# Hybrid decoder layer on eight cores: where the last three-head outputs, the residual and the output weights lie, and where their projection stands

## Chip, cores and metric

The kernel runs on the 8 cores of one Trainium2 chip, each with the same program and its own slice of the sequence. The metric is device time in microseconds of the slowest core. Engines: PE (TensorE, with PEld for its weight loads), DVE (VectorE), ACT (ScalarE), POOL (GpSimd), and SP, which issues most of the DMAs.

## What is computed

One decoder layer on x of 2048 tokens by 1024 channels. From the reference, cut to what matters here:

```
h    = rmsnorm(x, norm_w)
proj = h @ w_in                        # gq gk gv gz | gb ga | dq dk dv dz
q, k, v = silu(causal_conv4(gq, gk, gv))
q, k = l2norm(q), l2norm(k)
o_a  = gated_delta_rule(q, k, v, g, beta)       # 4 heads x 128, recurrent
o_a  = rmsnorm(o_a, gdn_norm_w) * silu(gz)
o_b  = diff_attention(dq, dk, dv, slopes, lam)  # 4 heads x 128, causal
o_b  = rmsnorm(o_b, diff_norm_w) * (1 - lam_init) * silu(dz)
out  = rmsnorm(x + concat(o_a, o_b) @ w_out, final_norm_w)
```

## The kernel before

Each core owns 256 tokens (two tiles of 128), the last ones of its input, and computes everything earlier that these need: the keys and values of all 2048 positions and the whole recurrence up to its own tokens. Input x is normalised, transposed and kept in SBUF as two f16 parts, `xTh` and `xTl`; every weight of a projection is scaled and split in the same way into `W` (four slots, eight weights of 128 columns for each of four heads). A projection is three f16 matmuls per 128 channels (high by high, high by low, low by high). The recurrence of a head goes over 16 chunks of 128 tokens, three steps each on PE: s1 is the product KS of the state S with the chunk's keys, s2 the triangular factor's product with Rt (its copy on ACT is `vn`), s3 the update of S. For the last two chunks, which the core owns, s1 also multiplies the queries (`OO`, line 1154, scaled by ACT into `o1r`) and s3 adds the second half of the output (line 1185). Between them `y` and `z2` invert the triangular blocks of the next groups.

Attention of the core's two query tiles runs beside it: `sc` (scores), `ex` (exponentials), `prg` (the difference of the two maps), `pt` (transposes), `pv` (the product with v). A head's two outputs go through DRAM (`o_scr`) for heads 0 to 2 and stay in SBUF (`osb`) for head 3. At the end the output projection is done in two parts: `oa` for the three earlier heads of both groups (18 matmuls of 512 columns for each half row of each tile, 72 in all, line 1253) and `ob` for head 3 (6 for each, 24 in all). Ahead of them `oin` loads the earlier heads' outputs, `on` (lines 1887 to 1894) scales their rows, `ota` transposes them; `obn` and `otb` do this for head 3. `wol` loads the eight blocks of the output weights, `wo` splits them (ACT high, DVE low); `xin` loads the residual. After `ob`, ACT sums squares, POOL takes the inverse norm, DVE scales, SP stores.

Where things lie: the earlier heads' outputs (`early`) in `kkv`, the tile of keys and values of the attention, so that `oin` waits until all scores are done (line 930); the residual (`xr`) in `A`, the tile of the recurrence's masks, so that `xin` waits for the last of its readers; the output weights' staging is the one tile `wst`, so that each load waits for the split of the one before.

What sets the order: nothing is scheduled by the hardware. `schedule` (line 272) gives each step a position from tables of numbers (`LAG`, `OFFSETS`, `CHAINS`, ...), sorts them, and `SHIFT` moves kinds on an engine; each engine then runs its own steps in this order and waits on semaphores. A step that waits holds up everything behind it on its engine, DMA issues on SP too.

The lines that matter most:

```
954   pe.wait_ge(pre_in, 16 * PRE)
...
1150  pe.wait_ge(state, (NT - 1) * h + i)
1151  if i >= FIRST:
1152      c = i - FIRST
1153      wait(pe, oc_s, OT * h + c)
1154      pe.matmul(OO, Cq[:, c * P:(c + 1) * P], S[:], start=True, stop=True).then_inc(os_mm, 1)
...
1156      pe.wait_ge(o1_sb, OT * h + c + 1)
1157  pe.matmul(KS, ck(h, i), S[:], start=True, stop=True).then_inc(ks_mm, 1)
```

Of the kernel before, what the change touches and what calls it, by code (L numbers as in the profile page):

```python
# [75 lines left out]
def key_groups(t):  # L76
# [18 lines left out]
DIFF = (None, (78.417, 139.498), (152.308, 215.972), (230.273, 283.793))
CHAINS = ((58.813, 119.325), (122.524, 189.245), (192.684, 259.055), (259.405, 323.18))
SCORES = (2.982, 2.809, 0.852, 1.866)
FIRST_WEIGHTS = (-0.739, -0.6, 3.365, 8.917)
LAG = {"gb_y": 0.486, "gb_gram": 4.905, "x_load": 1.519, "x_norm": 0.664, "x_step": 1.463, "ba": 1.839, "gates": 2.447,
       "w_load": 0.33, "w": 2.2, "tap": 0.612, "tap_step": 0.4, "silu": 2.5, "gb": -3.053, "gbm": 0.256, "gram": 1.33,  # L100
       "grama": 0.816, "gdump": 1.769, "gread": 5.055, "tv": 2.743, "sub": 4.203, "tput": 16.554, "tget": 21.423, "oq":
       4.089, "e2": 1.497, "gq": 4.809, "expand": 2.214, "ofin": 1.907, "sc": 1.0, "map": 4.133, "ex": 4.322, "pr":
       10.192, "prg": 11.623, "prg_step": 0.64, "pt": 14.3, "pt_step": 0.643, "pv": 17.799, "pvf": 19.095, "wol":
       -0.881, "oin": 6.604, "on": 1.025, "ota": 1.065, "oa": 5.961, "oa_step": 2.908, "obn": 1.456, "w_low": 0.93,
       "wo": 1.979, "wo_step": 2.304, "x_first": -3.0, "gates_gram": 7.2, "gates_gb": 5.826, "gram_step": 2.51,
       "gate_step": 1.0, "lam_in": 3.501, "full": 0.5}
SHIFT = {"tensor": {"s2": 0.152, "s1": 0.215},
         "scalar": {"prg": -1.27},
         "vector": {"convb": 0.175},
         "gpsimd": {"sub": 9.368, "gram": 2.117},  # L110
         "sync": {"xq": -0.034}}


OFFSETS = {("ba", 2): 0.79, ("ba", 3): 2.064, ("gbm", 1, 1): 1.818, ("gram", 0, 2): 0.775, ("grama", 0, 0): -0.258,
# [4 lines left out]
           -0.661, ("w_low", 20, 1): -1.628, ("w_low", 22, 1): -1.989, ("w_low", 9, 1): -0.622, ("xa", 0): -12.207, ("y",  # L119
           0, 3, 0): -0.127, ("y", 2, 1, 1): -1.894, ("y", 2, 2, 2): 0.685, ("y", 2, 3, 0): -0.482}  # L120
# [147 lines left out]
WEIGHT_AT = {key: n for n, key in enumerate(WEIGHTS)}  # L268

def schedule():
# [94 lines left out]
    x_read = ends_of[H - 1]["dv", 1]  # L367
    wol_at = max(x_read + LAG["wol"], staged_at + 0.1)
# [3 lines left out]
    oin_at = base + LAG["map"] + LAG["ex"] + LAG["oin"]  # L372
    last_y = max(pos for pos, step in PLANS[H - 1] if step[0] == "y")
    oa_at = max(oin_at + LAG["oa"], last_y + LAG["oa"], wol_at + LAG["wo_step"] * KT)
    add(oin_at, "oin")
    add(last_y + 1, "xin")
    for u in range(OT):
        add(oin_at + LAG["on"] + u, "on", u)
        for side in range(2):
            add(oin_at + LAG["on"] + u + LAG["ota"] + 0.3 * side, "ota", u, side)  # L380
        for half in range(2):
            add(oa_at + LAG["oa_step"] * (2 * u + half), "oa", u, half)
    ob_at = 0
# [147 lines left out]
def build(nc, x_d, w_d, wba_d, conv_d, wout, norm_w, a_log, dt_bias, gdn_norm_w, lambda_q1, lambda_k1, lambda_q2,  # L531
# [3 lines left out]
    with ctx:  # L535
# [3 lines left out]
        def sem(name):  # L539
# [98 lines left out]
        early = kkv[:, 0:OT * 2 * (H - 1) * P].rearrange("p (u n) -> p u n", u=OT)  # L638
        xr = flat[:, 0:2 * D].rearrange("p (u n) -> p u n", u=2)
# [42 lines left out]
        wo_land, wo_hi, wo_lo = sem("wo_land"), sem("wo_hi"), sem("wo_lo")  # L682
        f_row, f_x, f_o, f_st = sem("f_row"), sem("f_x"), sem("f_o"), sem("f_st")
# [115 lines left out]
        PRE, CONST, LATE, KEYS = 4, 4, 11, 2  # L799
# [6 lines left out]
        def _(sp):  # L806
# [18 lines left out]
            for kind, *a in ORDER["sync"]:  # L825
# [96 lines left out]
                elif kind == "wol":  # L922
# [1168 lines left out]
```

## Time and profile before

| | |
|---|---|
| median of 3 runs | 785.17 us (782.17 to 786.37) |
| the profiled execution | 780.14 us; span of its slowest core (5) 778.3 us |
| spans of the eight cores | 772.6 to 778.3 us |
| busy: PE, PEld, DVE, ACT, POOL | 687.8 (88%), 483.9, 467.7 (60%), 334.2, 214.6 us |
| matmuls | 6997 |
| DMA | 46082 packets, 48.86 MB, mean 63 GB/s |
| mean granted clock, core 5 | 0.962 of 2.4 GHz |

A row of the timeline reads: start, duration, engine, line, operation, out<-in, shape, count, and in brackets the idle time of the engine just before it and what ended it. Matmuls on PE overlap, so the distance of their starts is their rate. A clock of 0.5 is the lower of TensorE's two levels, 1.2 GHz.

### The profile page before, as it was taken

Reading aid. Unit: us, or ns where it says so; the run is one execution under the profiler, and the core shown is the slowest. Engines: PE = TensorE matmul, PEld = TensorE weight load, DVE = VectorE, ACT = ScalarE, POOL = GpSimd, SP = SyncE. Lnnn points to the kernel's source line nnn. Section 1 sums busy time; section 2 is a strip of 40 time slices with the busy share of each in tenths; the row PEclk is TensorE's granted clock in tenths of the full one; section 3 lists DMA queues with packets and bytes.
Section 4 is the critical chain, followed back from the end, with each engine's and each line's share of the span. In section 5 each row is a group of like instructions: output and inputs, shape, how many; then the busy total and the mean of one; then the engine's idle time right before and its main releaser. Section 6 shows DMA issues by size and latency. Waiting matters only on the chain. (4 is left out here: it accounts for less than half of the span.)

```text
span 778.3 us, 17991 instructions; the slowest of 8 cores (772.6 to 778.3 us)
## 1 busy us (share of the span) xinstructions
PE 687.8 (88%) x6997; PEld 483.9 (62%) x6997; DVE 467.7 (60%) x1137; ACT 334.2 (43%) x775; POOL 214.6 (28%) x473
## 2 busy tenths in 40 slices
PE   1898889899899989999899999999997899868786
PEld 1866565576555755796576566975674586666552
DVE  2698584466977752745776743558854643546634
ACT  3665351346536432452642433534633333363511
POOL 1321036263115515201136144011245360101010
PEclk9998999999999999999999999999998999978698
DMA  7444020423111221310001222111101331210201
GB/s 252 142 136 147 3 85 20 109 69 75 57 33 44 60 69 35 76 43 18 30 18 59 56 64 48 56 43 33 29 27 43 80 79 56 83 55 1 96 28 54
DMA packets 46082, 48.86 MB, mean 63 GB/s; under 512 B 29040, under 2 KB 33840, under 8 KB 45872
## 3 DMA queue, kind: packets, MB, share of 16 engines
q1 hardware_dynamic: 45424, 47.08, 21.3%
q8 instruction: 56, 0.92, 0.5%
q10 hardware_dynamic: 576, 0.65, 0.3%
q14 instruction: 26, 0.21, 0.1%
HBM read 40.60 MB, written 7.11 MB: 61 GB/s over the span
## 5 line engine op out<-in xcount | busy, mean ns | idle before, releaser
L985 PE MATMUL bank<-xTh,W 128*128 128x512 f16 (+3 forms) x944 | 284.0, 361 | 5.0 <-DVE W L1528 4.9
L985 PE MATMUL bank<-xTl,W 128*128 128x512 f16 (+3 forms) x472 | 168.8, 360 | 0.0
L985 PEld LDWEIGHTS bank<-xTh,W 128*128 128x128 f16 x944 | 92.8, 100 | 86.5 <-issue 10.7
L985 PE MATMUL bank<-W,xTh 128*128 128x128 f16 x1280 | 117.5, 221 | 0.3 <-DVE kkv L1528 0.3
L985 PE MATMUL bank<-W,xTl 128*128 128x128 f16 x640 | 112.9, 221 | 0.0
L985 PEld LDWEIGHTS bank<-W,xTh 128*128 128x128 f16 x1280 | 100.3, 99 | 7.9 <-issue 5.8
L985 PEld LDWEIGHTS bank<-xTl,W 128*128 128x128 f16 x472 | 47.0, 99 | 29.1 <-issue 1.4
L985 PEld LDWEIGHTS bank<-W,xTl 128*128 128x128 f16 x640 | 63.4, 99 | 0.0
L1999 POOL TENSOR_TENSOR TU<-TC,block 128x256 f32<-128x256 f32 x32 | 25.9, 832 | 134.7 <-PE bank L1171 130.2
L1528 DVE SCALAR_TENSOR_TENSOR W<-wst,W 128x512 f16<-128x512 f32 x60 | 43.5, 730 | 16.4 <-ACT W L1260 16.3
L1528 DVE SCALAR_TENSOR_TENSOR kkv<-bank,kkv 128x512 f16<-128x512 f32 x32 | 22.0, 689 | 43.9 <-ACT kkv L1260 43.9
L1260 ACT ACTIVATE raw<-bank 128x512 f32<-128x512 f32 (+1 forms) x36 | 20.7, 574 | 60.4 <-PE bank L985 60.1
L1977 POOL TENSOR_TENSOR prod<-A,T 64x15 f32<-64x15 f32 (+7 forms) x120 | 44.0, 366 | 9.4
L1980 POOL TENSOR_TENSOR T<-T,prod 64x15 f32<-64x15 f32 (+7 forms) x120 | 42.5, 354 | 9.4
L1180 PE MATMUL bank<-vn,kd 128*128 128x128 f32 x120 | 27.4, 312 | 18.3 <-ACT vn L1260 18.2
L1822 DVE CUSTOM_DVE_ANT_0 SC<-bank,keys 128x512 f32<-128x512 f32 (+2 forms) x64 | 38.8, 635 | 6.4 <-PE bank L1197 6.3
L1260 ACT ACTIVATE vn<-bank 128x128 f32<-128x128 f32 x64 | 17.6, 275 | 54.6 <-PE bank L1171 54.4
L1958 POOL TENSOR_TENSOR nr<-nr,nhalf 128x4 f32<-128x4 f32 x16 | 16.8, 1051 | 87.7 <-DVE nr L1732 87.7
L1260 ACT ACTIVATE W<-wst 128x1024 f16<-128x1024 f32 x30 | 31.5, 1051 | 18.9 <-DMA wst<-in_w 18.9
L1678 DVE SCALAR_TENSOR_TENSOR Cv<-raw,cw,Cv 128x512 f32<-128x512 f32 x48 | 37.8, 787 | 1.0
L1763 DVE COPY_PREDICATED TU<-level,bank 128x512 f32<-128x512 uint8 x32 | 23.3, 728 | 24.7 <-PE bank L1139 24.6
L1678 DVE SCALAR_TENSOR_TENSOR Ck<-raw,cw,Ck 128x512 f32<-128x512 f32 x48 | 37.3, 778 | 1.1
(217 smaller groups left out, 1337.3 us busy)
## 6 DMA issues: line engine op xcount, KB each, us to landing
wst<-in_w SPq DMA_DIRECT2D x30, 512.0 KB, 3.8
SC<-in_x SPq DMA_DIRECT2D x16, 512.0 KB, 4.8
A<-g_scr SPq DMA_DIRECT2D x16, 256.0 KB, 3.7
a_scr<-A SPq DMA_DIRECT2D x16, 256.0 KB, 2.2
wst<-in_w_out SPq DMA_DIRECT2D x8, 512.0 KB, 3.8
keys<-in_c_keys SPq DMA_DIRECT2D x1, 1024.0 KB, 10.5
A<-a_scr SPq DMA_DIRECT2D x64, 8.0 KB
TC<-t_scr SPq DMA_DIRECT2D x16, 64.0 KB, 4.2
```

Source lines behind the costliest of these rows:

```text
L985: mm = pe.matmul(dst, lhs, rhs, start=start, stop=stop)
L1180: pe.matmul(DS, kd[:, g % 2, j, :], vn[:], start=True, stop=True).then_inc(ds_mm, 1)
L1260: return nc.scalar.activation(out_, in_, func, **kw)
L1528: return dve.scalar_tensor_tensor(out=dst, in0=src, scalar=scale, in1=hi, op0=ALU.mult, op1=ALU.subtract)
L1678: op = dve.scalar_tensor_tensor(out=dst, in0=src, scalar=tap_w, in1=dst, op0=ALU.mult, op1=ALU.add)
L1763: dve.copy_predicated(TU[:, g % 2, :, :, :], level[:, v, :, :][:, :, None, :].to_broadcast([P, 2, GC, 64]), ZB[v % 2][:].rearrange("p (s c ...
L1822: dve.tensor_tensor_reduce(SC[:, m, cols], src[:, 0:front * P], keys[:, cols], 1.0, -3e38, ALU.add, ALU.max, sm[:, at + b:at + b + 1]).the ...
L1958: pool.tensor_tensor(nr2[:, h % 2, RT, at], nr2[:, h % 2, SSE, at], nhalf[:].to_broadcast([P, GC]), ALU.pow)\
L1977: pool.tensor_tensor(prod16[on, below, known], A16[on, below, k:k + 1].to_broadcast(shape), T16[on, k:k + 1, known].to_broadcast(shape), A ...
L1980: pool.tensor_tensor(T16[on, below, known], T16[on, below, known], prod16[on, below, known], ALU.add)\
L1999: op = pool.tensor_tensor(TU[:, g % 2, side, :, :].rearrange("p c (b j) -> p c b j", b=64 // BB), rows, mask, ALU.mult)
```

## The change

`early` and `xr` move into the four weight slots that come free last (`TAIL_WEIGHTS`: those of `q`, `gz`, `dk` and `dv` of head 3), one tile each, with a semaphore for each tile; `oin` becomes two steps and `xin` too, each waiting for the last projection that reads its slot. The output weights go through two staging tiles in turn, `wst` and `wst1` (the buffer of the convolved values, free after the last `tv`). With the earlier heads' outputs there sooner, `on`, `ota` and `oa` are put among the last recurrence chunks of head 3. `OO` gets a bank of its own (one of two that `z2` took in turn), KS is issued ahead of it and three waits go. The four loads behind `pre_in` get a semaphore each. The tables have new numbers throughout.

```diff
-DELTA = (None, (67.969, 111.101), (133.331, 178.538), (209.575, 252.241))
+DELTA = (None, (67.934, 111.093), (133.43, 179.036), (211.732, 252.686))
...
-    wol_at = max(x_read + LAG["wol"], staged_at + 0.1)
+    wol_at = max(ends_of[H - 1][last_reader((0, 1))[::2]] + LAG["wol"], staged_at + 0.1)
...
-    oin_at = base + LAG["map"] + LAG["ex"] + LAG["oin"]
-    oa_at = max(oin_at + LAG["oa"], last_y + LAG["oa"], wol_at + LAG["wo_step"] * KT)
-    add(oin_at, "oin")
-    add(last_y + 1, "xin")
+    free_at = [ends_of[H - 1][LAST_UNIT[WEIGHTS[w]][::2]] + LAG["w_load"] for w in TAIL_WEIGHTS]
     for u in range(OT):
+        add(max(free_at[u], free_at[0] + 0.01 * u) + LAG["oin"], "oin", u)
+        add(max(free_at[OT + u], free_at[OT] + 0.01 * u), "xin", u)
+    on_at = max(free_at[OT - 1] + LAG["oin"], ends_of[H - 1][last_reader((2,))[::2]] - LAG["ota"])
+    oa_at = max(on_at + LAG["oa"], wol_at + LAG["wo_step"] * KT) + LAG["oa_wo"]
...
-        early = kkv[:, 0:OT * 2 * (H - 1) * P].rearrange("p (u n) -> p u n", u=OT)
-        xr = flat[:, 0:2 * D].rearrange("p (u n) -> p u n", u=2)
+        slots = [W[:, w % NW, :, :, :].rearrange("p t k n -> p (t k n)").bitcast(F32) for w in TAIL_WEIGHTS]
+        early = [slots[u][:, 0:2 * (H - 1) * P] for u in range(OT)]
+        xr = [slots[OT + u] for u in range(OT)]
+        wo_in = (wst[:], wst1)
...
-        KS, TR, DS, OO = (RB[:, n * P:(n + 1) * P] for n in range(4))
+        KS, TR, DS = (RB[:, n * P:(n + 1) * P] for n in range(3))
+        OO = ZB[1][:, 0:P]
...
-                    wait(sp, wo_lo, k)
-                    sp.dma_start(wst[:], wout[k * P:(k + 1) * P, :]).then_inc(wo_land, 16)
+                    if k == 1:
+                        sp.wait_ge(*turn_bank(("tv", H - 1, NG - 1))[1:])
+                    wait(sp, wo_lo, k - 1)
+                    sp.dma_start(wo_in[k % 2], wout[k * P:(k + 1) * P, :]).then_inc(wo_land[k % 2], 16)
                 elif kind == "oin":
-                    sp.wait_ge(score, 10 * OT * H)
+                    (u,) = a
+                    sp.wait_ge(*pj_bank(LAST_UNIT[WEIGHTS[TAIL_WEIGHTS[u]]])[1:])
...
-            pe.wait_ge(pre_in, 16 * PRE)
+            pe.wait_ge(ident_in, 16)
...
-                    T_, Z = TU[:, g % 2, 0, :, :], ZB[v % 2]
+                    T_, Z = TU[:, g % 2, 0, :, :], ZB[0]
...
                     pe.wait_ge(state, (NT - 1) * h + i)
+                    pe.matmul(KS, ck(h, i), S[:], start=True, stop=True).then_inc(ks_mm, 1)
                     if i >= FIRST:
                         c = i - FIRST
                         wait(pe, oc_s, OT * h + c)
                         pe.matmul(OO, Cq[:, c * P:(c + 1) * P], S[:], start=True, stop=True).then_inc(os_mm, 1)
-                        pe.wait_ge(o1_sb, OT * h + c + 1)
-                    pe.matmul(KS, ck(h, i), S[:], start=True, stop=True).then_inc(ks_mm, 1)
...
-            dve.wait_ge(pre_in, 16 * PRE)
+            dve.wait_ge(nw_in, 16)
...
                         dve.wait_ge(ds_mm, (NT - 1) * h + i + 1)
-                        if i >= FIRST:
-                            dve.wait_ge(o2_mm, OT * h + i - FIRST + 1)
```

How the order moves, at three places. First SP's queue from the last weight of the projections on (L849, L877 load weights; L907, L935 the mask of `e2`; L889 to L918 store the inverted blocks; L901, L929 read them back; L927, L957 are `wol`, L936, L965 `oin`, L942, L971 `xin`). Before:

```order
L849 DMA wst<-in_w 128x1024
L907 DMA E2<-g_scr 128x256
L889 DMA t_scr<-T16 64x256
L890 DMA t_scr<-U16 64x256
L927 DMA wst<-in_w_out 128x1024
L901 DMA TC<-t_scr 128x8x16 x2
L927 DMA wst<-in_w_out 128x1024 x7
L942 DMA A<-in_x 128x1024 x2
L936 DMA kkv<-o_scr 128x384 x4
```

With the change, the same place:

```order
L877 DMA wst<-in_w 128x1024
L965 DMA W<-o_scr 128x384 x2
L935 DMA E2<-g_scr 128x256
L965 DMA W<-o_scr 128x384 x2
L917 DMA t_scr<-T16 64x256
L918 DMA t_scr<-U16 64x256
L957 DMA wst<-in_w_out 128x1024
L957 DMA Cv<-in_w_out 128x1024
L929 DMA TC<-t_scr 128x8x16 x2
```

The four loads of the earlier heads' outputs went from the end to ahead of the stores of the inverted blocks, and the output weights alternate between two tiles; further on, not shown, the two loads of x stand after the fifth and the eighth of them.

Second, PE around chunk 7 of head 3 (before: L1142 the last `z2`, L1082 transposes of keys, L1157 KS, L1171 s2, L1209 transposes of `pt`). Before:

```order
L1142 MATMUL bank<-Ys,TU 64x64 x4
L1082 MATMUL bank<-ident,Ck 128x128 x4
L1157 MATMUL bank<-S,Ck 128x128
L1171 MATMUL bank<-Rt,UF 128x128
L1209 MATMUL bank<-ident,SC 128x128 x4
```

With the change, from the end of `oa 0 1` to the start of `oa 1 0` (L1278 `oa`, L1180 KS, L1171 the last `z2`, L1111 transposes of keys, L1196 s2):

```order
L1278 MATMUL bank<-xTh 128x512
L1278 MATMUL bank<-xTl,xTh 128x512
L1278 MATMUL bank<-xTh,xTl 128x512
L1180 MATMUL bank<-S,Ck 128x128
L1171 MATMUL bank<-Ys,TU 64x64 x4
L1111 MATMUL bank<-ident,Ck 128x128 x4
L1196 MATMUL bank<-Rt,UF 128x128
L1278 MATMUL bank<-xTh 128x512
L1278 MATMUL bank<-xTl,xTh 128x512
L1278 MATMUL bank<-xTh,xTl 128x512
```

Pieces of 18 `oa` matmuls now stand here: `oa 0 0` between s1 and s2 of chunk 6, `oa 0 1` after s3 of chunk 6, `oa 1 0` after s2 of chunk 7 and `oa 1 1` after s2 of chunk 8.

Third, PE from the last `pv` to the first projection after it (L1222 `pv`, L1239 `ota`, L1154 `OO`, L1157 KS, L1171 s2, L1180 s3, L1185 the second half of the output, L1253 `oa`). Before:

```order
L1222 MATMUL bank<-kkv,SC 128x128 x48
L1239 MATMUL bank<-ident,kkv 128x128 x3
L1154 MATMUL bank<-S,Cq 128x128
L1157 MATMUL bank<-S,Ck 128x128
L1239 MATMUL bank<-ident,kkv 128x128 x3
L1171 MATMUL bank<-Rt,UF 128x128
L1180 MATMUL bank<-vn,kd 128x128
L1185 MATMUL bank<-vn,AQ 128x128
L1154 MATMUL bank<-S,Cq 128x128
L1157 MATMUL bank<-S,Ck 128x128
L1253 MATMUL bank<-xTh 128x512
```

With the change (L1247 `pv`, L1180 KS, L1184 `OO`, L1196 s2, L1205 s3, L1210 the second half of the output, L1264 `otb`, L1278 `ob`):

```order
L1247 MATMUL bank<-kkv,SC 128x128 x48
L1180 MATMUL bank<-S,Ck 128x128
L1184 MATMUL bank<-S,Cq 128x128
L1196 MATMUL bank<-Rt,UF 128x128
L1205 MATMUL bank<-vn,kd 128x128
L1210 MATMUL bank<-vn,AQ 128x128
L1180 MATMUL bank<-S,Ck 128x128
L1184 MATMUL bank<-S,Cq 128x128
L1196 MATMUL bank<-Rt,UF 128x128
L1210 MATMUL bank<-vn,AQ 128x128
L1264 MATMUL bank<-ident,osb 128x128 x2
L1278 MATMUL bank<-xTh 128x512
```

The `ota` transposes are gone from here, KS stands ahead of `OO` in both own chunks, and the first projection matmuls after the last s3 are those of `ob`.

## Rows read from the trace of the kernel before

**Rows 1.** Busy time by engine in stretches, core 5: stretch, length, PE, PEld, DVE, ACT, POOL, PEclk, DMA.

```profile
640.00:688.23 48.23, 44.71 (x570) 34.31 (x567) 21.73 (x50) 17.58 (x34) 4.19 (x6) 0.96 0.27 74
688.23:713.52 25.29, 18.02 (x185) 14.20 (x181) 13.38 (x29) 11.77 (x25) 3.38 (x8) 0.73 0.07 22
713.52:741.70 28.18, 20.80 (x163) 16.46 (x162) 18.19 (x52) 13.47 (x26) 0.00 (x0) 0.76 0.20 66
771.00:778.30 7.30, 0.00 (x0) 0.00 (x0) 3.23 (x3) 1.15 (x2) 1.03 (x3) 0.68 0.35 144
```

**Rows 2.** The chain of waits in order of time, near its end: start, us, what.

```profile
746.87 0.80 PE bank L1157 x2
747.66 4.99 PE bank L1253 x18
...
761.93 9.08 PE bank L1253 x42
```

**Rows 3.** Timeline of the start: the first norm, the first normalised tiles, the first projection.

```profile
8.91 0.55 POOL L1938 TENSOR_TENSOR xsm<-xsm,nhalf 128x1 f32<-128x1 f32 x1
...
13.65 2.48 DVE L1617 SCALAR_TENSOR_TENSOR vb<-SC,xsm,kd 128x1024 f32<-128x1024 f32 x2 [12.60 <-DMA cw<-in_conv]
...
24.02 0.27 PE L985 MATMUL bank<-xTh,W 128*128 128x128 f16 x1 [3.05 <-DVE W L1528]
```

**Rows 4.** DMA issues of the first 40 us: KB each, median us to landing.

```profile
kd<-in_norm_w ACTq DMA_DIRECT2D x1, 512.0 KB, 6.8
...
cw<-in_conv ACTq DMA_DIRECT2D x1, 24.0 KB, 11.5
```

**Rows 5.** Waits of PE, 44 to 640 us: us in total, times, longest.

```profile
PE bank L1157 <- ACT o1r L1260: 3.3, 6, 0.7
```

**Rows 6.** Timeline of SP from 600 us and of POOL.

```profile
635.54 0.45 SPq L889 DMA_DIRECT2D t_scr<-T  x1
...
651.33 36.94 SPq L927 DMA_DIRECT2D wst<-in_w_out  x7
...
661.46 2.40 POOL L1999 TENSOR_TENSOR TU<-TC,block 128x256 f32<-128x256 f32 x2 [18.18 <-PE bank L1171]
```

**Rows 7.** Timeline of PE in the last chunks.

```profile
695.54 0.80 PE L1180 MATMUL bank<-vn,kd 128*128 128x128 f32 x2 [4.76 <-ACT vn L1260]
...
736.49 1.62 PE L1239 MATMUL bank<-ident,kkv 128*128 128x128 f32 x6 [0.56 <-DVE kkv L1893]
737.90 3.62 PE L1222 MATMUL bank<-kkv,SC 128*128 128x128 f16 x48
...
747.45 0.63 PE L1253 MATMUL bank<-xTh 128*128 128x512 f16 x1
747.88 0.63 PE L1253 MATMUL bank<-xTl,xTh 128*128 128x512 f16 x1
```

**Rows 8.** Timeline of ACT before vn of chunk 6.

```profile
692.30 1.06 ACT L1260 ACTIVATE xTh<-wst 128x1024 f16<-128x1024 f32 x1 [2.02 <-DMA wst<-in_w_out]
693.26 1.97 ACT L1260 ACTIVATE SC<-SC,sm,headc 128x1920 f32<-128x1920 f32 x1
...
695.23 0.25 ACT L1260 ACTIVATE vn<-bank 128x128 f32<-128x128 f32 x1
```

**Rows 9.** Timeline of the engines after the last recurrence chunk.

```profile
753.24 0.49 PE L1185 MATMUL bank<-vn,AQ 128*128 128x128 f32 x2 [0.37 <-ACT vn L1260]
...
754.91 0.71 POOL L1938 TENSOR_TENSOR sm<-sm,nhalf 128x1 f32<-128x1 f32 x1
...
758.32 0.34 DVE L1808 SCALAR_TENSOR_TENSOR osb<-oc,sm,gz 128x128 f32<-128x128 f32 x1
...
759.81 0.35 DVE L1893 TENSOR_SCALAR osb<-osb,xsm 128x256 f32<-128x256 f32 x1
...
761.55 0.38 PE L1239 MATMUL bank<-ident,osb 128*128 128x128 f32 x2
...
762.45 0.49 DVE L1908 TENSOR_TENSOR xTl<-bank,xTh 128x128 f16<-128x128 f32 x2
```

More of the change, by code:

```diff
@@ L95 @@
[L95 to L106, printed above, removed]
[4 rows of a table added]
@@ new lines @@
+         "sync": {}}
+OFFSETS = {("ba", 12): 0.604, ("ba", 14): 0.34, ("ba", 2): 0.913, ("ba", 3): 2.064, ("full", 1, 2): 1.161, ("gate_g",):
+           0.407, ("gbm", 1, 1): 1.818, ("gq", 2): -1.444, ("gram", 0, 2): 0.775, ("gram", 2, 0): 0.581, ("grama", 1, 0):
+           -0.78, ("grama", 2, 1): -0.372, ("ota", 1, 1): 0.386, ("otb", 0): -0.492, ("pt", 3, 1, 3): -0.145, ("pv", 2, 0):
[7 rows of a table added]
+           0): 0.431, ("sc", 3, 0, 2): 0.468, ("w_low", 0, 0): -8.539, ("w_low", 0, 1): -8.735, ("w_low", 1, 0): -5.336,
+           ("w_low", 1, 1): -5.246, ("w_low", 20, 1): -1.628, ("w_low", 28, 1): -0.932, ("w_low", 3, 0): -1.024, ("w_low",
+           3, 1): -1.278, ("w_low", 8, 1): -1.793, ("w_low", 9, 0): -1.709, ("w_low", 9, 1): -0.959, ("wl", 5): 0.245,
+           ("wo", 7): -1.097, ("xa", 0): -47.234, ("xb", 0): -2.984, ("xb", 1): 0.33, ("xb", 8): 0.431, ("y", 0, 0, 0):
+           -1.094, ("y", 0, 2, 0): 0.565, ("y", 0, 3, 0): -0.579, ("y", 2, 2, 2): 0.685, ("y", 2, 3, 0): -0.862, ("z2", 0,
+           3, 0): -1.151}
@@ L268, with last_reader @@
 WEIGHT_AT = {key: n for n, key in enumerate(WEIGHTS)}
+UNIT_ORDER = [unit for _, unit in MAIN_UNITS]
+LAST_UNIT = {}
+for unit in UNIT_ORDER:
+    LAST_UNIT[weight_of(unit)] = unit
+TAIL_WEIGHTS = sorted(range(GROUPS_W * H - NW, GROUPS_W * H), key=lambda w: UNIT_ORDER.index(LAST_UNIT[WEIGHTS[w]]))
+def last_reader(groups):
+    readers = [(kind, H - 1, i) for g in groups for kind, i in (("conv", g), ("conv", NG + g), ("dk", g), ("dv", g))]
+    return max(readers, key=UNIT_ORDER.index)
 def schedule():
@@ L681, in build @@
         o_out = [sem("o_out0"), sem("o_out1")]
-        wo_land, wo_hi, wo_lo = sem("wo_land"), sem("wo_hi"), sem("wo_lo")
-        f_row, f_x, f_o, f_st = sem("f_row"), sem("f_x"), sem("f_o"), sem("f_st")
+        wo_land, wo_hi, wo_lo = [sem(f"wo_land{n}") for n in range(2)], sem("wo_hi"), sem("wo_lo")
+        f_row, f_st = sem("f_row"), sem("f_st")
+        f_x, f_o = [[sem(f"{n}{u}") for u in range(OT)] for n in ("f_x", "f_o")]
         f_max, f_cl, f_rec, f_ms, f_n, f_hi, f_lo, f_ev, f_sq, f_ra, f_r, f_out = [sem(n) for n in (
@@ L1229, in _ @@
                         pe.wait_ge(f_n, u + 1)
-                        src = [early[:, u, n * P:(n + 1) * P] for n in range((H - 1) * side, (H - 1) * (side + 1))]
+                        src = [early[u][:, n * P:(n + 1) * P] for n in range((H - 1) * side, (H - 1) * (side + 1))]
                     else:
@@ L1260, in a_ @@
                 return nc.scalar.activation(out_, in_, func, **kw)
-            for dst, src in ((nwrow, norm_w.to_broadcast([P, D])), (ident[:], c_ident), (wba, wba_d), (cw[:], conv_d)):
-                act.dma_start(dst, src).then_inc(pre_in, 16)
+            for dst, src, landed_ in ((nwrow, norm_w.to_broadcast([P, D]), nw_in), (ident[:], c_ident, ident_in),
+                                      (wba, wba_d, wba_in), (cw[:], conv_d, cw_in)):
+                act.dma_start(dst, src).then_inc(landed_, 16)
             act.wait_ge(ones_set, 1)
@@ L1880, in _ @@
                     if kind == "on":
-                        dve.wait_ge(f_o, 16 * 2 * OT)
-                        rows = early[:, u, :]
+                        dve.wait_ge(f_o[u], 16 * 2)
+                        rows = early[u]
                     else:
```

80 lines of the change are left out of this document (42 added, 38 removed), and 15 rows, old and new, of tables (OFFSETS, UNIT_OFFSETS).

## The prediction

> **What bounds the kernel now.** I read the spans of the cores first: core 5 is the slowest with 778.3 us, and all eight lie within 6 us of it, so one core's story holds for the rest. Then the busy time of each engine, where PE has 88% of the span: over most of the program the kernel is bound by PE, and only time in which PE waits, or runs at the lower of its two clocks, can be won. The stretches show where that is. From 640 to 688 us, while the last projections of head 3 run, PE is busy 44.71 of 48.23 us. In the two stretches after it, where only the recurrence of head 3 and its attention are left, PE is busy 18.02 of 25.29 us at a granted clock of 0.73, then 20.80 of 28.18 us at 0.76 [rows 1]. The chain of waits ends in one block: after KS of chunk 15 at 746.87 us nearly everything up to 771 us is the output projection on line 1253 [rows 2]: 18 matmuls, two more pieces of 18, and a last row of 42 that holds the fourth `oa` and all four `ob`. The row of 42 takes 9.08 us, 0.216 us each, which is the 2.4 GHz level. So 72 `oa` matmuls (three heads of each group), worth 15.5 us at that rate, stand at the very end of a program whose PE idled 14.6 us in the 53 us before. The start is the other hole: DVE sits idle 12.60 us until the last of four small loads has landed, though POOL has the first tile's inverse norm at 9.46 us [rows 3].
>
> **The change part by part.** The sum is made against the profiled execution, 780.14 us with its span of 778.3 us; the median of the three runs, 785.17 us, is 0.6% above it, and I take the difference off that median.
>
> *Start.* The four loads behind `pre_in` get semaphores of their own, and DVE waits for `norm_w` alone. It is issued at 0.7 us and lands 6.8 us later; the load DVE waited for takes 11.5 us [rows 4]. So the first normalised tile can start at about 9.5 instead of 13.65 us, 4.1 us sooner. Not all of it reaches PE: the new order on DVE puts the low part of weight 0 (two of 0.69 us), which needs ACT's high part, ahead of the first tile's low part. Walking the new order through with the durations of the old rows, the first projection starts near 20.3 us instead of 24.02 [rows 3], and by the third tile's transposes 2.9 us of lead are left. **Minus 2.9** (0 if loads of x set the pace, minus 4.1 at most).
>
> *The bank of the own chunks' products.* `OO` moves to a bank of its own, so KS is issued first and no longer waits for ACT to copy `o1r`. PE lost 3.3 us in six such waits in heads 0 to 2 [rows 5]. PE is the bound there, so they count. **Minus 3.3** (0 if the next wait takes their place). `z2` now always writes one bank; it costs nothing, as each level's `z2` already waited for the copy of the level before (`tu`). The table's other moves shift steps by a place or two in all heads; I take them at 0.
>
> *SP's queue.* The four loads of three heads' outputs now stand ahead of the load for `e2`, the two `t_scr` stores and the first output weights, and wait there for the `q` and `gz` projections of head 3 (before, they waited for the last scores). The stores went out at 635.54; they must now follow the `gz` projection and the two loads, near 641. Their reader, `expand`, ran at 661.46 [rows 6]. Even with the read-back behind it some 12 us of slack remain: 0. The load for `e2` goes out some 4 us later, and still lands while POOL is at the substitution that is queued ahead of it: 0. The residual's two loads move from 720 us to between the output weights; nobody waits for them before the first `oa` is drained.
>
> *Output weights.* Seven of the eight loads went out over 36.94 us [rows 6], each behind the split of the one before, and DVE and ACT stood in their queues behind that split. With two buffers each load has about twice the time. PE's 3.5 us of waits between 640 and 688 [rows 1] are the most this can give; against it stand the 12 transposes of `ota`, moved in here, at full clock about 1.9 us, and on DVE the two row scalings `on` of some 2 us each. **Minus 0.6** (minus 1.6 to plus 4).
>
> *The 72 `oa` matmuls go in between chunks 6 and 8.* From s1 of chunk 6 to s1 of chunk 9 PE worked 18.02 us at 0.73 of full clock, 13.2 us at full clock. With 15.5 us of `oa` that is 28.7 us against 25.29: **plus 3.4** if PE is dense and at 2.4 GHz throughout; plus 15.5 if nothing is absorbed. The largest hole there, 4.76 us up to 695.54, was ACT's: vn of chunk 6 stood behind the last output weight and an exponential of 1.97 us [rows 7, 8]. In the new order vn is ahead of that exponential. I take **plus 5.0**, near the dense end, because the holes are longer than the 3.9 us pieces only once.
>
> *The attention of the last query tile, to its PV.* PV at 737.90 stood behind `ota 0` (1.62 us), which itself waited for the row scaling `on` on DVE; the low part of the last `pt` stood behind that scaling too [rows 7]. Both leave. **Minus 1.5.** The two own chunks lose two waits of 0.55 us [rows 5], and the state update no longer waits for the output product: **minus 1.4** (to minus 2.5 at full clock).
>
> *After KS of chunk 15, at T.* Before, 31.4 us to the end (746.87 to 778.3). Now: KS, OO and s2 at the half rate, 0.80 each [rows 2], 2.4; vn 0.35; o2 to the inverse norm, 753.24 to 755.62, 2.4; the gated output and the row scaling, 758.32 to 760.16, 1.9 with its release; `otb` to the low part, 761.55 to 762.94, 1.4 [rows 9]. The last `ob` pair could start at T+8.4, but `ob 0 1` is on PE until T+10.0. Its 12 matmuls, half of them at the half rate (0.43 apart at 747.45 and 747.88 [rows 7]) and half at 0.216, end at T+13.9; the rest is as before, 7.3 us [rows 1]: T+21.2. **Minus 10.2** (minus 8.9 with all at half, minus 13.6 with everything at full).
>
> What sets the rate of the last `ob` is told by the rows: the `oa` began at 0.43 us after a stretch at 0.76, and reached 0.216 a few matmuls on [rows 1, 2, 7]. The Trainium skill (TensorE: Matmul & The Clock Gate, section "HAM oscillation — how this bites in real kernels") says that bursts of matmuls behind idle gaps each start at the lower clock. By it the change takes away what raised the clock for `ob`, and the term would be minus 8.9 rather than minus 10.2; the trace agrees as far as the first `oa` go.
>
> The sum: −2.9 −3.3 −0.6 +5.0 −1.5 −1.4 −10.2 = −14.9 us; 785.17 − 14.9 = **770.3 us**.
>
> **The rivals.** *Nothing is absorbed.* Each `oa` piece stands whole in the chain from s1 to s2 to s3, plus 15.5 instead of plus 5.0: −4.4, **780.8 us**. For it: the recurrence is a chain, and PE takes its queue in order. Against it: 7.3 us of idle and the low clock in just that stretch [rows 1].
>
> *The early gains are taken back.* At the start the loads of x, in heads 0 to 2 the next wait, eat the 2.9 and the 3.3: −8.7, **776.5 us**. For it: PE's waits in heads 0 to 2 have many releasers, of which `o1r` is one, and the table moves steps around them.
>
> *Slower: the clock stays low between the chunks.* If the stretch of chunks 6 to 8 is granted c on average, it takes 28.7/c us. It eats the whole gain at 28.7/c = 25.3 + 19.9, c = 0.63; at 0.55 it is 21.9 us more than I forecast, **792.2 us**. For it: this very stretch was granted 0.73 with holes in it [rows 1]. Against it: the last main projection runs right up to it, and the pieces fill the holes that lowered the clock.
>
> **How the numbers follow.** Forecast 0.66, nothing absorbed 0.13, early gains taken back 0.14, clock stays low 0.07. A measurement here tells about 0.5%, 3.9 us, from no change. The forecast and nearly all of the second rival are faster by more than that, the first rival half: 0.86 faster. Its other half and a little of the rest give 0.08 for the same; the low clock 0.06 for slower. The low end of the range, 762, has every term near its better bound (−4.1, −3.3, −1.6, then 3.4 − 1.5 − 2.5 − 13.6); the high end, 782, takes in both rivals that stay below 785.
>
> **What would show it.** Right: DVE's first idle time ends near 9.5 us by something other than the load of the convolution weights; no PE wait on `o1r` before KS; the four `oa` pieces between 680 and 710 us at about 0.216 us a matmul, PE busy over 90% there; after KS of chunk 15 only 24 projection matmuls, and about 21 us to the end. Wrong: `oa` rows 0.43 apart; PE waiting before the first `oa` for `wo_lo`; new waits on `expand` behind SP; a main phase longer than before by microseconds.

## The result and the profile after

The changed kernel is faster: 766.38 us median of four runs (754.68 to 785.93) against 784.76 us, and the ratio of the compared runs is 0.9636, 95% interval 0.9589 to 0.9682. Measured once more with the experiments it gave 0.9674 (0.9640 to 0.9708), which is 25.5 us less. The first ratio is 28.6 us less. I forecast 14.9 us less, and the low end of my range, 762 us, does not reach down to either. Two of the four executions, the profiled one among them, had cores at a lower granted clock (in the profile cores 6 and 7 at 0.937 and 0.935, the others at 0.966 to 0.974), so the ratio is that of the other two, the rows are those of core 5 (span 749.5 us) and the means those of cores 0 to 5.

The start, on DVE, then on PE, timeline of core 5:

```profile
10.39 1.28 DVE L1643 SCALAR_TENSOR_TENSOR vb<-SC,xsm,kd 128x1024 f32<-128x1024 f32 x1 [9.35 <-POOL xsm L1963]
```

```profile
11.82 1.94 PE L1027 MATMUL bank<-ident,vb 128*128 128x128 f32 x8 [11.82 <-DVE vb L1643]
...
20.39 0.31 PE L1014 MATMUL bank<-xTh,W 128*128 128x128 f16 x1
```

DVE no longer waits for the convolution weights [rows 3] but for POOL's inverse norm. It starts at 10.39 us here, and at 9.30 to 10.56 us over the six cores, where I had 9.5. The first projection starts at 20.39 us, as I worked out (20.3).

The waits of PE, 44 to 640 us, core 5 (total us, times, longest):

```profile
PE bank L1205 <- ACT vn L1285: 8.7, 5, 3.4
PE bank L1099 <- DVE Ck L1714: 3.1, 5, 1.1
PE bank L1146 <- POOL TU L2024: 2.8, 3, 1.2
PE bank L1099 <- DVE A L1774: 2.3, 1, 2.3
...
PE bank L1196 <- DVE Rt L1804: 2.1, 3, 1.4
PE bank L1049 <- DVE sc L1597: 1.6, 1, 1.6
```

The wait on `o1r` [rows 5] is gone, and so are others that I had not counted; below they are set against the old tables.

The last chunks in stretches, core 5 (columns as in [rows 1]): s1 of chunk 6 to s1 of chunk 9, then to KS of chunk 15, then to the last `ob`:

```profile
666.62:695.96 29.34, 28.06 (x235) 17.13 (x231) 14.63 (x31) 10.46 (x23) 3.38 (x8) 1.00 0.06 18
695.96:728.79 32.83, 24.82 (x184) 19.23 (x184) 15.29 (x45) 14.10 (x29) 1.43 (x7) 0.69 0.04 13
728.79:741.75 12.96, 9.76 (x36) 4.62 (x36) 7.23 (x23) 3.50 (x12) 1.85 (x6) 0.74 0.03 10
```

The first stretch took 25.29 us at 0.73 before [rows 1]; with the 72 `oa` matmuls in it PE is busy 28.06 of 29.34 us at full clock. The end, timeline of PE:

```profile
728.79 0.49 PE L1180 MATMUL bank<-S,Ck 128*128 128x128 f32 x2 [0.22 <-DVE S L1818]
...
732.62 0.69 PE L1264 MATMUL bank<-ident,osb 128*128 128x128 f32 x2 [1.54 <-DVE osb L1918]
734.41 0.58 PE L1278 MATMUL bank<-xTh 128*128 128x512 f16 x1 [1.10 <-issue]
734.79 0.63 PE L1278 MATMUL bank<-xTl,xTh 128*128 128x512 f16 x1
735.22 0.63 PE L1278 MATMUL bank<-xTh,xTl 128*128 128x512 f16 x1
...
739.15 0.38 PE L1278 MATMUL bank<-xTh,xTl 128*128 128x512 f16 x1
739.37 0.38 PE L1278 MATMUL bank<-xTh 128*128 128x512 f16 x1
```

The first ten of the 24 `ob` start 0.43 us apart, the rest come at 0.216. From KS of chunk 15 at 728.79 to the end of the span it is 20.7 us; I had T+21.2.

So the end of the program fell out as forecast, and the surplus is ahead of it. The start of the last main projection (mean of cores 0 to 5) tells it: 683.8 us before, 671.5 after, 12.3 us sooner, where the start, the bank and the output weights were to give 6.8. The lead grows over the whole phase: 4.1 us at the first projection, 5.1 after 768 of the 3336 matmuls, 7.2 after 1440, 10.3 after 2016, 12.3 at the end.

### The profile page after: what moved, and what is told of

Its sections match the earlier page's. It is cut to its first block and busy times, and to the rows that moved or that the text cites. A ratio compares the mean times of both kernels' runs of the same rounds, so it can differ in the third digit from the quotient of the medians.

```text
span 773.2 us, 17987 instructions; the slowest of 8 cores (749.5 to 773.2 us)
## 1 busy us (share of the span) xinstructions
PE 699.3 (90%) x6997; PEld 489.6 (63%) x6997; DVE 466.9 (60%) x1137; ACT 333.3 (43%) x775; POOL 211.8 (27%) x473
## 5 line engine op out<-in xcount | busy, mean ns | idle before, releaser
L1014 PE MATMUL bank<-xTh,W 128*128 128x512 f16 (+3 forms) x944 | 287.9, 364 | 0.8 <-issue 0.8
L1014 PE MATMUL bank<-xTl,W 128*128 128x512 f16 (+3 forms) x472 | 171.0, 365 | 0.0
L1014 PE MATMUL bank<-W,xTh 128*128 128x128 f16 x1280 | 119.4, 224 | 0.6 <-DVE W L1554 0.5
L1014 PE MATMUL bank<-W,xTl 128*128 128x128 f16 x640 | 115.0, 224 | 0.0
L1285 ACT ACTIVATE raw<-bank 128x512 f32<-128x512 f32 (+1 forms) x36 | 20.7, 574 | 58.2 <-PE bank L1014 57.9
L1205 PE MATMUL bank<-vn,kd 128*128 128x128 f32 x120 | 27.5, 313 | 11.2 <-ACT vn L1285 11.2
```

The source lines that it names most:

```text
L1014: mm = pe.matmul(dst, lhs, rhs, start=start, stop=stop)
L1205: pe.matmul(DS, kd[:, g % 2, j, :], vn[:], start=True, stop=True).then_inc(ds_mm, 1)
L1285: return nc.scalar.activation(out_, in_, func, **kw)
```

## The experiments

Theory T1: the surplus comes from the renumbered tables, which I took at 0. Rival T2: the edits of the code give more than the rows on which I priced them. Each ratio is to the kernel before, measured beside it, with its 95% interval; a difference of two ratios is uncertain by some 3 to 4 us. Progress is the mean of cores 0 to 5 of the profiled execution: the start of the last main projection, from there to KS of chunk 15, from there to the last `ob`; the cores of one kernel lie up to 15 us apart in the first, 0 to 5 us in the others. The changed kernel (two profiles) and its three variants that only move the `oa` have their last main projection at 669.6 us in the mean (666.8 to 671.5).

| kernel | ratio | us against before | last main | to KS 15 | to last `ob` |
|---|---|---|---|---|---|
| before | 1 | | 683.8 | 59.5 | 23.9 |
| changed | 0.9636 (0.9589 to 0.9682) | −28.6 | 671.5 | 62.4 | 12.9 |
| changed, again | 0.9674 (0.9640 to 0.9708) | −25.5 | 671.1 | 61.3 | 13.2 |
| own bank alone | 0.9947 (0.9927 to 0.9967) | −4.1 | 681.5 | 57.4 | 22.6 |
| split loads alone | 0.9945 (0.9924 to 0.9965) | −4.3 | 680.6 | 59.6 | 23.9 |
| new numbers alone | 0.9954 (0.9934 to 0.9974) | −3.6 | 675.9 | 62.3 | 23.6 |
| changed, old numbers | 0.9836 (0.9810 to 0.9862) | −12.8 | 678.1 | 64.7 | 12.7 |
| changed, old start | 0.9717 (0.9690 to 0.9744) | −22.2 | 674.8 | 61.6 | 12.5 |
| changed, old rest | 0.9832 (0.9801 to 0.9863) | −13.2 | 676.9 | 65.0 | 12.6 |
| changed, old offsets | 0.9823 (0.9798 to 0.9849) | −13.9 | 678.7 | 65.0 | 12.8 |
| changed, old lags | 0.9757 (0.9723 to 0.9791) | −19.1 | 675.2 | 59.9 | 12.0 |
| changed, old s1, s2, s3 | 0.9726 (0.9709 to 0.9742) | −21.5 | 673.2 | 61.2 | 13.5 |
| changed, other old offsets | 0.9743 (0.9713 to 0.9773) | −20.1 | 674.8 | 62.0 | 13.2 |
| changed, `oa` last | 0.9699 (0.9673 to 0.9726) | −23.6 | 666.8 | 53.5 | 22.6 |
| changed, one stage | 0.9812 (0.9783 to 0.9840) | −14.7 | 675.6 | 66.6 | 13.1 |
| changed, one `oa` last | 0.9654 (0.9617 to 0.9692) | −27.1 | 668.0 | 57.8 | 14.5 |
| changed, two `oa` last | 0.9686 (0.9663 to 0.9710) | −24.6 | 670.6 | 56.8 | 17.0 |

### Whose gain: tables or code

The changed kernel with the old numbers:

```diff
-DIFF = (None, (76.88, 140.001), (151.514, 214.703), (230.791, 282.611))
+DIFF = (None, (78.417, 139.498), (152.308, 215.972), (230.273, 283.793))
...
```

> The changed kernel with every number of the order's tables put back to the kernel before, but for the lags of the steps that the change moves (wol, wo, oin, on, ota, oa, obn). Theory T1, the renumbered tables made the part of the gain that I did not forecast: the last main projection comes near 677 us on undisturbed cores where the changed kernel has it near 668 and the kernel before near 684; the time is about 9 us over the changed kernel, ratio to before about .975. Rival T2, the edits of the code made it (own bank, four semaphores, two buffers give back more than their rows showed): the last main projection stays near 668 us, ratio about .964. Both: the tail behind the last main projection stays at 80 to 84 us, as in the changed kernel.

And the kernel before with the new ones, the same lines the other way:

> The kernel before with nothing changed but the numbers of the order's tables (those of the changed kernel; the lags of the steps that the change moves stay as before). T1: about 9 us faster than before, ratio about .988, the last main projection near 675 us. T2: no difference, ratio .997 to 1.003; a third possibility, that the two only work together (the tables were drawn up for the own bank), gives no difference here and about .97 or .975 for the changed kernel with the old numbers.

T1 holds for the main phase: 678.1 us against 669.6 with the changed code (671.5 and 671.1 in the changed kernel's own two profiles), 675.9 against 683.8 with the code before, 8.5 and 7.9 us for the same numbers. T2 does not: the code alone makes 5.7 us there (683.8 to 678.1), where I forecast 6.8. In the code before the numbers lose 2.5 us again behind the last main projection (59.5 + 23.9 to 62.3 + 23.6), which leaves 5.4 us by progress; its time shows 3.6 us. In the changed code they are worth 12.7 us of time (0.9836 to 0.9674). Up to 3 us of that are of my own making, since I had dropped three offsets of the moved steps (`ota`, `otb`, `wo`) with the old numbers: PE then waits 1.66 us for the low part of the output weights ahead of the first `oa`, and from the last main projection to KS of chunk 15 it takes 64.7 us instead of 62.4 and 61.3. The same three are missing in "old rest" and "old offsets" below.

Most of it is idle time of PE: ahead of the last main projection PE idles 66.0 us in the kernel before (mean of six cores) and 60.0 with the new numbers alone; in the changed code it idles 60.0 with the old numbers and 53.9 with the new ones (the five profiles above). That is 6 us of the 8 in both; the other 2 are busy time, for which no row gives a reason.

Where the idle time went is told by the waits of PE, 44 to 640 us, core 5, changed kernel with the old numbers:

```profile
PE bank L1172 <- ACT vn L1252: 9.5, 8, 4.2
PE bank L1066 <- DVE Ck L1681: 4.9, 8, 1.3
PE bank L1016 <- DVE sc L1564: 3.3, 1, 3.3
PE bank L1133 <- ACT Ys L1252: 3.2, 3, 1.7
PE bank L1163 <- DVE Rt L1771: 2.8, 8, 0.6
PE bank L1008 <- DVE xTl L1618: 2.6, 3, 1.2
...
PE bank L981 <- DVE W L1521: 1.9, 2, 0.9
...
PE bank L1113 <- DVE A L1741: 1.7, 1, 1.7
PE bank L1113 <- POOL TU L1991: 1.4, 2, 0.8
```

Against the rows after (not all of them are shown above): `Ys` 3.2 to 0, `xTl` 2.6 to 0.6, `W` 1.9 to 0, `Ck` 4.9 to 3.1, `sc` 3.3 to 1.6, `A` ahead of the solve 1.7 to 0.4, `vn` 9.5 to 8.7; the wait on POOL's `TU` grew most, 1.4 to 2.8. No row holds more than 3.2 us of the difference. What one such row is made of can be seen on ACT, with the old numbers (PE waits 1.70 us for this `Ys`, up to 144.97 us):

```profile
143.10 1.06 ACT L1252 ACTIVATE W<-wst 128x1024 f16<-128x1024 f32 x1 [7.07 <-DMA wst<-in_w]
144.06 0.58 ACT L1252 ACTIVATE kkv<-bank 128x512 f16<-128x512 f32 x1
144.54 0.38 ACT L1252 ACTIVATE Ys<-bank 128x256 f32<-128x256 f32 x1
```

and with the new ones:

```profile
138.56 1.06 ACT L1285 ACTIVATE W<-wst 128x1024 f16<-128x1024 f32 x1 [6.16 <-DMA wst<-in_w]
139.52 0.37 ACT L1285 ACTIVATE Ys<-bank 128x256 f32<-128x256 f32 x1
139.78 0.59 ACT L1285 ACTIVATE kkv<-bank 128x512 f16<-128x512 f32 x1
```

`Ys`, for which PE waits, and a copy into `kkv` have changed places, by one place in ACT's queue behind a weight that comes late. That is worth 0.5 us of the 1.70, the distance from 144.06 to 144.54. The rest is PE's own queue. With the old numbers six projection matmuls stand ahead of the product that reads `Ys`, from 141.81 us on:

```profile
142.90 0.38 PE L981 MATMUL bank<-xTh,W 128*128 128x512 f16 x1
144.97 0.33 PE L1133 MATMUL bank<-TU,Ys 64*64 64x64 f32 x4 [1.70 <-ACT Ys L1252]
```

With the new ones there are twelve, from 137.38 us on, 1.3 us more work in just that gap:

```profile
139.76 0.38 PE L1014 MATMUL bank<-xTh,W 128*128 128x512 f16 x1
140.07 0.33 PE L1166 MATMUL bank<-TU,Ys 64*64 64x64 f32 x4
```

### Which numbers

> The changed kernel itself once more, as the mark for the runs beside it, since its first ratio of .9636 rests on few runs. If the tables' 2% (from .9836 with the old numbers) is real, it comes at .962 to .966; the progress of the cores (744 us at the last ob matmul against 767 before) says .968 to .970, and then the move of the oa pieces (.9699 with them at the end) is worth nothing.

It came at 0.9674, between these two ranges, and its interval overlaps that of the first measurement (0.9636). The differences below are to 0.9674.

The old numbers of the start and the weights alone (x tiles, gates, first weights):

```diff
-FIRST_WEIGHTS = (-1.169, -0.6, 3.779, 11.256)
+FIRST_WEIGHTS = (-0.739, -0.6, 3.365, 8.917)
...
```

> The changed kernel with the old numbers of the start and of the weights alone (x tiles, ba, gates, first weights, w_low, taps), the rest as in the change. The waits of PE that the tables remove in the main phase are of two kinds: on DVE for low parts of weights and for the gates (3.1 + 1.9 + 1.7 us, against 2.9 us more for the first tile), which belong to these numbers, and on ACT and DVE in the recurrence. If the start holds the gain: +5 us or more over the changed kernel; if it is in the recurrence's numbers: 0 to +3 us.

The rest old, these new:

```diff
-CHAINS = ((58.813, 119.325), (122.555, 189.245), (192.655, 259.017), (259.405, 323.18))
+CHAINS = ((58.813, 119.325), (122.524, 189.245), (192.684, 259.055), (259.405, 323.18))
...
```

> The other half: the changed kernel with the old numbers of everything but the start and the weights (recurrence, solve, attention, planner). If the gain is in the recurrence's numbers: +7 to +10 us over the changed kernel, and the last main projection near 676 to 678 us instead of 668; if it is in the start's: +3 us or less.

The start is worth 3.4 us of time, within the intervals, and 5.2 us of the main phase; the rest is worth 12.4 us of time (the dropped offsets in it) and 7.3 us of the main phase. So the larger part of the gain is in the recurrence, the solve and the attention. Dividing these, single offsets old, then lags, shifts and chain ends old (a piece of each table):

```diff
-OFFSETS = {("ba", 12): 0.604, ("ba", 14): 0.34, ("ba", 2): 0.913, ("ba", 3): 2.064, ("full", 1, 2): 1.161, ("gate_g",):
...
```

> The changed kernel with the old single offsets of steps (recurrence, solve, attention) and the new general numbers (lags, shifts, chain ends). The half with all of these old stood at .9832 against .9674 for the changed kernel, 12.4 us. If the gain sits in the single offsets: +6 us or more; if in the general numbers: 0 to +4 us. If the numbers only work together, both halves lose most of it.

```diff
-SCORES = (2.952, 2.929, 0.878, 1.937)
+SCORES = (2.982, 2.809, 0.852, 1.866)
...
```

> The other half of that: the changed kernel with the old general numbers (lags of the solve, the recurrence's outputs and the attention, shifts of kinds on an engine, chain ends) and the new single offsets. If the gain sits in the general numbers: +6 to +12 us over the changed kernel, the wait of the solve's matmuls on ACT's copy Ys back at 3 us; if in the offsets: 0 to +4 us.

Old offsets alone lose all of it (678.7 us, +11.7 us of time, the dropped offsets in it), old lags alone 5.6 us of the main phase (+6.5 us of time). In the main phase the two halves lose 9.1 and 5.6 us where the whole loses 7.3, so what one half is worth depends on the other. The offsets once more, the recurrence's and the others apart (entries out of the table):

```diff
-("s1", 0, 14): -0.711, ("s1", 0, 6): -0.329, ("s1", 1, 14): 0.206
+("s1", 1, 14): 0.206
...
```

> The changed kernel with the old single offsets of the recurrence's three steps alone (s1, s2, s3); all other numbers as in the change. With all single offsets old (and the three of the moved steps dropped) the last main projection came at 678.7 us on the mean of six cores against 668.5 in kernels with the new numbers, and the time was 11.7 us longer. If it sits in the recurrence's places: last main projection at 675 or later, ratio .976 or above; if in the solve's: 668 to 671, ratio .967 to .971; if in many places alike: in between for this one and the next.

```diff
-("y", 0, 0, 0): -1.094, ("y", 0, 2, 0): 0.565, ("y", 0, 3, 0): -0.579
+("y", 0, 3, 0): -0.127
...
```

> The rest of that: the changed kernel with the old single offsets of the solve, the Gram matrices, attention and later weights, the recurrence's new. If the gain sits in the solve's places: last main projection at 675 or later, ratio .976 or above, and the solve's wait on ACT's copy Ys back; if in the recurrence's: 668 to 671, ratio .967 to .971.

4.1 and 5.4 us of time, 3.6 and 5.2 us of the main phase: in between, for both. With the second PE waits 1.5 us on `Ys` again (L1133, mean of six cores, 0.1 with the new numbers). With the first it waits 6.5 us on `Rt`, where it waits 2.1 with all numbers new and 2.7 with all old: a mixture makes waits that neither table has, so these halves do not say where the gain came from. What the rows show is many small waits and no single place.

### The parts that I had priced

```diff
-        KS, TR, DS, OO = (RB[:, n * P:(n + 1) * P] for n in range(4))
+        KS, TR, DS = (RB[:, n * P:(n + 1) * P] for n in range(3))
+        OO = ZB[1][:, 0:P]
...
```

> The kernel before with the own chunks' products in a bank of their own and KS issued first, and nothing else. My forecast: the six waits on o1r of heads 0 to 2 go, 3.3 us, and in the last two chunks about 1.4 us, together -4.7 us, ratio .994. T2 in its form for this edit: 8 us or more, ratio .990 or below. Next wait takes their place: ratio .999 or above.

4.1 us of time, near my 4.7, but by progress in other places: 2.3 us in the main phase (I had 3.3) and 3.4 behind it (I had 1.4).

```diff
-            pe.wait_ge(pre_in, 16 * PRE)
+            pe.wait_ge(ident_in, 16)
...
-            dve.wait_ge(pre_in, 16 * PRE)
+            dve.wait_ge(nw_in, 16)
```

> The kernel before with the four small loads behind semaphores of their own, and nothing else. My term: the first projection 2.9 us sooner by the third tile's transposes (0 to 4.1), ratio .996. In the kernel before the order on DVE is the old one, so the first tile's low part comes ahead of the weight's: the first projection may come up to 4.1 us sooner, near 20 us instead of 24.2. If the lead is lost again to the loads of x: ratio .999 or above.

4.3 us by time and 3.2 by progress (2.9 forecast).

```diff
-        wo_in = (wst[:], wst1)
+        wo_in = (wst[:], wst[:])
...
-                    wait(sp, wo_lo, k - 1)
+                    wait(sp, wo_lo, k)
```

> The changed kernel with the output weights staged through one buffer again. My term for the second buffer is 0.6 us (minus 1.6 to plus 4): the last output weight's low part then comes later, against a first oa matmul only 1.5 us behind the last main projection, where the kernel before had 60 us of slack for it. So: a wait of PE on the low part of the output weight ahead of the first oa of 2 to 8 us, and the time 2 to 8 us over the changed kernel; if the loads keep pace anyway, no difference.

10.8 us over the changed kernel, more than any of the terms. The first `oa`, timeline of PE, core 5:

```profile
683.29 0.61 PE L1276 MATMUL bank<-xTh 128*128 128x512 f16 x1 [4.23 <-DVE xTl L1552]
683.69 0.63 PE L1276 MATMUL bank<-xTl,xTh 128*128 128x512 f16 x1
684.12 0.63 PE L1276 MATMUL bank<-xTh,xTl 128*128 128x512 f16 x1
```

PE stands 4.2 us for the low part of the last output weight, and the `oa` that follow start at 0.43 us. A further 6 us go ahead of that, in the last 264 main matmuls (46.4 us, in the changed kernel 39.9 and 40.3), where PE idles 7.5 us instead of 2.9 (mean of six cores), on core 5 the longest time 2.5 us for a copy that DVE makes into `kkv`. So the second buffer, 0.6 us in my sum, is what the place of the `oa` rests on.

### The move itself

```diff
-    oa_at = max(on_at + LAG["oa"], wol_at + LAG["wo_step"] * KT) + LAG["oa_wo"]
+    oa_at = max(pos for pos, step in PLANS[H - 1] if step == ("walk", NG - 1, GC - 1, 0)) + 0.6
```

> The changed kernel with the three heads' projection (72 oa matmuls) and what follows it put back behind s1 of the last chunk, so that only the place of these pieces is undone. My terms for the move: +5.0 between chunks 6 and 8 comes back, -10.2 at the end is lost, and the other parts of the tail stay: about +5 us over the changed kernel, ratio to before .970; if the pieces between the chunks are absorbed better than I took, +8 to +9, ratio about .975; if the pieces cost as much there as at the end, no difference.

0.9699 against 0.9674 and 0.9636: with the `oa` back at the end the kernel is 2 us slower by the later of the two measurements, inside their intervals, where my terms gave 5. By progress it is not slower at all, but its main phase, which the edit does not touch, is 4 us shorter than in the changed kernel; from the last main projection to the last `ob` it takes 76.1 us, the changed kernel 75.3 and 74.5. So the move is worth about 1 us there, which is not established. The same three stretches, core 5:

```profile
667.21:688.11 20.90, 16.50 (x162) 13.27 (x159) 11.86 (x27) 10.45 (x23) 3.26 (x8) 0.76 0.08 25
688.11:717.52 29.41, 21.07 (x185) 16.11 (x185) 15.39 (x45) 14.08 (x29) 1.43 (x7) 0.83 0.04 15
717.52:740.12 22.60, 22.23 (x107) 10.99 (x108) 10.04 (x27) 3.49 (x12) 1.68 (x6) 1.00 0.02 6
```

Chunks 6 to 9 take 20.9 us without the `oa` and 29.3 with them, where before they took 25.3: the 4.76 us hole on `vn` that the pieces were to fill [rows 7] closed for another reason, since the last output weight and the exponential no longer stand ahead of `vn`, as ACT's rows with the `oa` last show:

```profile
669.40 0.28 ACT L1285 ACTIVATE vn<-bank 128x128 f32<-128x128 f32 x1
669.70 1.99 ACT L1285 ACTIVATE SC<-SC,sm,headc 128x1920 f32<-128x1920 f32 x1
```

So the 72 matmuls cost 8.4 us of their 15.5 between the chunks, and what they save behind KS of chunk 15 is 9.6 (22.60 to 12.96). The middle stretch, 29.41 here and 32.83 with the move on core 5, differs by core and not by kernel: its mean over six cores is 31.3 us here and 31.9 and 30.8 in the two profiles of the changed kernel.

Two kernels put the last pieces behind o2 of chunk 15 (the second half of the output, L1213 below), their drains behind the last row scaling; the edit for one piece:

```diff
+            add(max(pos for pos, step in PLANS[H - 1] if step == ("walk", NG - 1, GC - 1, 2)) + 0.5 if u and half
+                else oa_at + LAG["oa_step"] * (2 * u + half), "oa", u, half)
-            add(oa_at + LAG["oa_step"] * (2 * u + half), "oa", u, half)
...
```

> The changed kernel with the last of the four oa pieces (18 matmuls) moved behind o2 of the last chunk, where PE idles 2.6 us and ob then runs at half rate; its drain on DVE stands behind the last row scaling. If the oa pieces between chunks 6 and 9 cost what the kernel with them at the end shows (9.2 us for 72, so 2.3 us for 18) and the piece at the end fills the idle time and keeps the clock up for ob (24 matmuls, of which some 12 ran at 0.43 us instead of 0.216): -2 to -5 us against the changed kernel, the last ob at full rate. If the clock does not rise in one piece, 18 matmuls at 0.43 us push the end out: +2 to +5 us.

> The changed kernel with the last two oa pieces behind o2 of the last chunk instead of one. One piece there took 4 us off the chunks and put 1.5 us on the end. A second takes 2.3 to 4 us off the chunks, but finds no idle time left: 18 matmuls at 0.216 us, +3.9 us at the end; together within 2 us of the kernel with one. If the first had not yet filled the hole: 2 to 4 us better than that.

One piece: 3.5 us off the chunks, 1.3 on the end. Here the first `ob` is at full rate behind it (core 5):

```profile
724.23 0.49 PE L1213 MATMUL bank<-vn,AQ 128*128 128x128 f32 x2 [0.37 <-ACT vn L1288]
...
728.44 0.38 PE L1267 MATMUL bank<-ident,osb 128*128 128x128 f32 x2
729.93 0.38 PE L1281 MATMUL bank<-xTh 128*128 128x512 f16 x1 [1.10 <-issue]
```

Two pieces: another 1.0 off, another 2.5 on; the 1.10 us of idle time ahead of the first `ob` stay as they are. By its ratio the kernel with one piece is 1.6 us ahead of the changed one beside it, but the intervals overlap, and the first measurement of the changed kernel is lower still: these 1.6 us are not established.

## Why the prediction was wrong

The direction and most terms stood; the time did not, mainly for one sentence. By the steps of the prediction:

- **Start, −2.9.** Right in size: 20.39 us for the first projection, 3.2 us of the main phase when done alone.
- **The bank, −3.3 in the main phase.** Right in the mechanism: no wait on `o1r`, 2.3 us there when done alone.
- **"The table's other moves shift steps by a place or two in all heads; I take them at 0."** This is the step that failed. They gave 8.5 us in the main phase of the changed code (6.8 against its own two profiles) and 7.9 in that of the code before. A shift by a place is small; but PE idled 66 us ahead of its last main projection (mean of six cores), some 20 at the start and the rest in dozens of waits of 0.2 to 4 us, and such a wait is made up of small moves in the queue of its releaser and in PE's own, as the rows on `Ys` show. I had this idle time in view and, of the waits behind the start, priced only the six that a line of code removed and those on the output weights. My range took the term at 0 at both ends, which is why it missed too. I had only a rival in which new waits take the gain back, none in which the moves bring one.
- **SP's queue, 0.** Right as far as the trace shows: POOL's products of the last solve (640.11 and 677.90 us) end their idle time with PE's bank, not with a load.
- **Output weights, −0.6.** The term is small as a difference to before (the last 264 main matmuls take 40.4 us before, 39.9 and 40.3 after), but one stage costs 10.8 us: cover for the `oa` that I named only as a bound of +4.
- **Chunks 6 to 9 with the `oa`, +5.0.** Right in size, in part by luck: 24.8 to 29.3 us (mean of six cores), +4.5, dense and at full clock. But the hole on `vn` closed without the pieces (25.3 to 20.9 us on core 5), and they cost 8.4 us of their own. I had counted on the pieces to fill that hole; that it closed by itself made up for what they cost.
- **The rest up to KS of chunk 15, −2.9.** Right in size: 33.4 to 31.9 and 30.8 us in the two profiles, −1.5 and −2.6.
- **After KS of chunk 15, −10.2.** Right in size: 23.9 to 12.9 and 13.2 us up to the last `ob`, −10.8. Two parts missed and nearly cancel on core 5: the last twelve `ob` start at T+10.6 instead of T+10.0, and all of them come at 0.216 us, where I had half of them at the half rate. Nine of the 24 `ob` ran at the half rate on most cores (6 to 11 over the six, 6 to 13 in the second profile). The Trainium skill (TensorE: Matmul & The Clock Gate, section "HAM oscillation — how this bites in real kernels") says that a burst of matmuls behind a DMA wait starts at the lower clock. The trace shows the like behind other waits: `ob` starts at 0.43 us behind 1.54 and 1.10 us of idle PE, and at 0.216 with the `oa` right ahead of it. An idle gap alone did not bring the lower clock: with one piece of `oa` ahead, 4 us of PE busy at a clock of 1.00, the same 1.10 us of idle stand before the first `ob`, and it runs at 0.216.

The three last terms are right as differences to the kernel before, but they do not say what the move is worth: had I asked what the end would be with everything done but the move, the hole on `vn` [rows 7, 8] would have told that some 4 us of the gain come without it. Of the sum, −14.9 forecast and about −8.5 for the numbers make −23.4; the two measurements are −25.5 and −28.6, with intervals of 3 to 4 us each way, so 2 to 5 us are not placed. From the other side, the changed code with the old numbers is 12.8 us under the kernel before, with up to 3 us lost to the dropped offsets: without the new numbers the sum of −14.9 would nearly have come out.

The rivals: *early gains taken back* did not happen; *nothing is absorbed* neither, though only 7 of 15.5 us are absorbed against the kernel with the `oa` last; the clock of chunks 6 to 9 was 1.00, not 0.55. Behind them it was 0.58 from chunk 11 to 15 on some cores (22.9 us there) and 0.72 on others (20.0 us).

## What to carry to other kernels

In a program whose order is written out in advance, renumbering is an edit like any other: set each wait of the busy engine against what stands ahead of its releaser, and ahead of the wait on the busy engine itself, in the old and the new order, or give the term a range as wide as the idle time that such waits add up to. Price a move against the kernel with all else changed, not against the one before, since another part of the change may close the hole that it was to fill. A buffer that seems to bring nothing may be what the new place depends on; ask what the place costs without it.

## What was not expected of the hardware

Cores with the same program took 20.0 or 22.9 us from chunk 11 to 15, at a granted clock of 0.72 or 0.58, in the same execution; the order alone does not settle the length of that stretch. It is not the move that does it: with the `oa` last the same stretch took 19.7 to 23.4 us over the six cores. Why a core takes one or the other is not shown.
